# Running means of a pooled mixer: band matrices on TensorE, or doubling sums on GpSimd

**Profiler page.** How to read it: one execution, slowest core, us unless ns; L and a number is a source line. 1 busy time by engine, 2 the same in 40 slices (tenths; PEclk the granted TensorE clock), 3 DMA queues, 4 the chain that set the end, 5 groups by cost and what they waited for, 6 DMA issues and landing times.

```text
span 2015.7 us, 28031 instructions
## 1 busy us (share of the span) xinstructions
PE 1915.7 (95%) x10572; PEld 1178.9 (58%) x10573; DVE 886.9 (44%) x1400; ACT 722.0 (36%) x1190; POOL 587.7 (29%) x624
## 2 busy tenths in 40 slices
PE   5997999989999999999999989999999999999998
PEld 3975333323333333333333279888888898898887
DVE  2646211212111212111222166658797575577983
ACT  3552111111111111111111156655665456646662
POOL 2321544433424443254534304000332030001340
PEclk8998999999999999999999989999999999999999
DMA  9999899998998999999999955445456464563553
GB/s 356 321 378 404 345 422 422 422 422 355 421 422 330 422 422 422 358 419 422 422 422 422 415 175 197 145 155 190 157 188 209 153 201 136 166 209 127 190 198 112
DMA packets 186557, 608.39 MB, mean 302 GB/s; under 512 B 10504, under 2 KB 115236, under 8 KB 133512
## 3 DMA queue, kind: packets, MB, share of 16 engines
q1 hardware_dynamic: 180976, 585.14, 75.6%
q0 software_dynamic: 5280, 22.00, 3.1%
q10 hardware_dynamic: 224, 0.19, 0.0%
HBM read 606.22 MB, written 9.26 MB: 305 GB/s over the span
## 4 chain that ended last, share of the span: by engine, by line
PE 71%; DMA 18%; DVE 5%; ACT 2%; SPq 2%; issue 1%; POOL 0%; DVEq 0%
PE bank L931 21%; PE bank L1318 15%; PE bank L969 11%; PE bank L1343 8%; DMA ring<-in_w_down 7%; PE bank L971 5%; DMA ring<-in_w_gate_up 4%; DMA side<-in_w_gate_up 3%; PE bank L1270 2%; DMA consts<-in_w_gate_up 2%; PE bank L1283 1%; DMA probs<-in_w_in 1%; PE bank L1040 1%; SPq L765 1%; DMA qkv<-in_w_gate_up 1%
## 5 line engine op out<-in xcount | busy, mean ns | idle before, releaser
L1318 PE MATMUL bank<-ring,qkv 128*64 128x512 f32 x2240 | 494.3, 595 | 24.9 <-DMA ring<-in_w_gate_up 19.4
L1318 PEld LDWEIGHTS bank<-ring,qkv 128*64 128x64 f32 x2240 | 155.3, 137 | 345.7 <-issue 294.1
L1802 DVE TENSOR_TENSOR split<-ring,split 128x2048 fp32r<-128x2048 f32 x104 | 249.4, 2398 | 115.4 <-ACT split L2243 115.2
L969 PE MATMUL bank<-hT_both,split 128*128 128x512 f32 x800 | 281.3, 396 | 0.4 <-DVE split L1802 0.4
L1343 PE MATMUL bank<-ring,qkv 128*64 128x512 f32 x1120 | 252.9, 597 | 7.0 <-DMA ring<-in_w_down 6.5
L2243 ACT ACTIVATE split<-ring 128x2048 fp32r<-128x2048 f32 x104 | 199.2, 1916 | 131.3 <-PE bank L931 126.2
L971 PE MATMUL bank<-hT_both,split 128*128 128x256 f32 x800 | 224.2, 280 | 0.0
L1790 DVE SCALAR_TENSOR_TENSOR out_halves<-bank,small,out_halves 64x512 fp32r<-64x512 f32 x70 | 52.5, 750 | 347.8 <-ACT out_halves L2226 347.3
L2215 ACT ACTIVATE qkv<-qkv 128x512 f32<-128x512 f32 x35 | 22.1, 631 | 499.7 <-DVE qkv L1776 499.7
L1776 DVE TENSOR_SCALAR qkv<-bank 128x512 f32<-128x512 f32 x35 | 24.2, 692 | 401.7 <-PE bank L1318 401.7
L2559 POOL TENSOR_TENSOR gated_hi<-probs 128x512 fp32r<-128x512 f32 x22 | 31.0, 1411 | 491.9 <-ACT probs L2388 491.9
(11 more groups left out here) (382 smaller groups left out, 3070.9 us busy)
## 6 DMA issues: line engine op xcount, KB each, us to landing
ring<-in_w_down SPq DMA_DIRECT2D x150, 1024.0 KB, 18.0
ring<-in_w_gate_up SPq DMA_DIRECT2D x70, 1024.0 KB, 19.2
probs<-in_w_gate_up SPq DMA_DIRECT2D x62, 1024.0 KB, 19.4
ring<-in_w_in SPq DMA_DIRECT2D x56, 1024.0 KB, 5.4
ring<-in_w_up SPq DMA_DIRECT2D x44, 1024.0 KB, 5.1
qkv<-in_w_gate_up SPq DMA_DIRECT2D x31, 1024.0 KB, 22.8
consts<-in_w_gate_up SPq DMA_DIRECT2D x31, 1024.0 KB, 21.8
side<-in_w_gate_up SPq DMA_DIRECT2D x31, 1024.0 KB, 24.7
```

What stands on the lines that cost most here:

```text
L969: pe.matmul(b[:, :].rearrange("p (h t) -> p h t", h=2), w_high[:, k, rows], hT_both[:, :, k, :], start=(k == 0), stop=False, skip_group_ch ...
L1318: last = pe.matmul(hidden[q][CAP * j:CAP * j + CAP, :], xgT[:, k % 4, k // 4, :], unit_at(k)[:, c:c + 512], start=False, stop=(k == KC - 1 ...
L1802: dve.tensor_tensor(low, unit_at(u % RING_L), high.bitcast(F32), ALU.subtract).then_inc(low_done, 1)
```

**Old kernel.**

| | before |
|---|---|
| time, median of 3 runs | 2021.63 us (2017.45 to 2023.2) |
| span of the profiled execution | 2015.7 us |
| PE busy (TensorE matmul) | 1915.7 us, 95% |
| DVE busy (VectorE) | 886.9 us, 44% |
| ACT busy (ScalarE) | 722.0 us, 36% |
| POOL busy (GpSimd) | 587.7 us, 29% |
| chain that ended last, by engine | PE 71%, DMA 18%, DVE 5%, ACT 2% |

**Task.**

```python
POOL_WINDOWS = (2, 4, 8, 16)
def pool_mixer(u, w_pool, pool_scale):
    ...
    cs = jnp.concatenate([jnp.zeros((B, 1, POOL_WIDTH), jnp.float32), jnp.cumsum(uf, axis=1)], axis=1)
    t = jnp.arange(S)
    outs = []
    for g, w in enumerate(POOL_WINDOWS):
        sl = slice(g * POOL_GROUP, (g + 1) * POOL_GROUP)
        lo = jnp.clip(t - w // 2, 0, S)
        hi = jnp.clip(t + w - w // 2, 0, S)
        csg = cs[..., sl]
        mean = (csg[:, hi] - csg[:, lo]) / (hi - lo).astype(jnp.float32)[None, :, None]
        diff = (mean - uf[..., sl]).astype(u.dtype)
        outs.append(jnp.einsum('bsc,cd->bsd', diff, w_pool[g]))
    return jnp.concatenate(outs, axis=-1) * pool_scale
```

**Patch.** The two units pu0 and pu1 are projected with channels on the partitions and tokens along the free axis, and ScalarE copies them into a buffer with eight zero columns on either side of each group's 256 tokens. GpSimd adds shifted copies: pairs, then sums of 4, 8 and 16 tokens, for the groups that need them, multiplies each group's window sums by the reciprocals of the window lengths, and subtracts the tokens. TensorE's band products and ScalarE's four copies of their results are gone. The products with the mixer's weights stand behind the turning of q and k in TensorE's program, and their four copies behind those of qturn and kturn in ScalarE's.

```diff
-    bands = []
-    for st in range(TT):
-        for w in WINDOWS:
-            lo, hi = np.clip(t - w // 2, 0, T), np.clip(t + w - w // 2, 0, T)
-            s = (st * P + np.arange(P))[:, None]
-            mean = np.where((s >= lo) & (s < hi), np.float32(1.0) / (hi - lo).astype(np.float32), 0.0)
-            bands.append(mean - (s == t))
-    parts["bands"] = np.concatenate(bands, 1)
+    shares = []
+    for w in WINDOWS:
+        lo, hi = np.clip(t - w // 2, 0, T), np.clip(t + w - w // 2, 0, T)
+        shares.append(np.float32(1.0) / (hi - lo).astype(np.float32))
+    parts["shares"] = np.tile(np.concatenate([*shares, np.zeros(4 * T, np.float32)])[None, :], (P, 1))
...
@@ plan_layer @@
     project(IN2[3:EARLY])
-    for g in range(4):
-        p.tile(f"diff{g}")
+    for n in ("qturn0", "qturn1", "kturn"):
+        p.tile(n)
     for g in range(4):
         p.tile(f"pool{g}")
-    for n in ("qturn0", "qturn1", "kturn"):
-        p.tile(n)
     p.attention("a", lambda: project(IN2[EARLY:11]))
...
@@ views @@
-        pu = vc = v2(3072)
+        vc = v2(3072)
...
+        padded = htok_t[:, 0:4 * (T + 16)].rearrange("p (g t) -> p g t", g=4)
+        windowed = padded[:, :, 8:8 + T]
+        pair_sums, other_sums = (a.rearrange("p (g t) -> p g t", g=2) for a in (
+            htok_t[:, 4 * (T + 16):6 * (T + 16)], qkv[:, 3072:3072 + 2 * (T + 16)]))
...
@@ TensorE, a layer @@
                 for n in IN2[3:EARLY]:
-                    (split_project_T if n[0:2] == "qc" else split_project)(n)
-
-                read("pu0", "pu1")
-                pe.wait_ge(bands_in, 16)
-                for g in range(4):
-                    b = take(f"diff{g}")
-                    for st in range(TT):
-                        last = pe.matmul(b[:, 0:T], pu[:, st, g * P:g * P + P], bands[:, st, g, :], start=(st == 0),
-                                         stop=(st == TT - 1))
-                    tile(last)
-                pe.wait_ge(params_in, 16 * PARAMS_IN * (l + 1))
-                for g in range(4):
-                    b = take(f"pool{g}")
-                    read(f"diff{g}")
-                    tile(pe.matmul(b[:, 0:T], wpool[:, g, :], diffT[:, g, :], start=True, stop=True))
+                    split_project_T(n)
+
                 pe.wait_ge(rope_ready, seen(rope_ready))
                 for i in range(2):
                     b = take(f"qturn{i}")
@@ -1390,6 +1377,10 @@
                         last = pe.transpose(b[:, g * T + tt * P:g * T + tt * P + P],
                                             kdup[:, tt, g, :, :].rearrange("p c d -> p (c d)"), ident)
                 tile(last)
+                pe.wait_ge(params_in, 16 * PARAMS_IN * (l + 1))
+                pe.wait_ge(windows_done, 2 * (l + 1))
+                for g in range(4):
+                    tile(pe.matmul(take(f"pool{g}")[:, 0:T], wpool[:, g, :], diffT[:, g, :], start=True, stop=True))
                 read("qturn0", "qturn1", "kturn")
                 group = HEADS // A_KV
                 scores("a", qTa, lambda h, o: kTa[o:o + DH, h // group, :])
...
@@ ScalarE, a layer @@
-                copy("pu0", pu[:, :, 0:256])
+                copy("pu0", windowed[:, 0:2, :])
                 act.wait_ge(qk_means, seen(qk_means))
                 act.activation(qkms, qkms, ACT.Sqrt, scale=1.0 / DH, bias=eps).then_inc(roots, 1)
                 take_high(l, 6)
-                copy("pu1", pu[:, :, 256:512])
+                copy("pu1", windowed[:, 2:4, :])
                 views = dict(qc=qTc, kc=kTc, vc=vc)
                 for u in (5, 6):
                     take_high(l, u + 2)
                     projections([IN2[u]], views)
-                for g in range(4):
-                    copy(f"diff{g}", diffT[:, g, :], width=T)
+                for i in range(2):
+                    copy(f"qturn{i}", qTa[:, 2 * i:2 * i + 2, :], scale=QK_SCALE)
+                copy("kturn", kTa)
                 for g in range(4):
                     n = f"pool{g}"
                     await_full(n)
                     leave(act.activation(mixT[:, 4 + g, :], bank(n)[:, 0:T], ACT.Copy, scale=c_pool[:, g:g + 1]), n)
-                for i in range(2):
-                    copy(f"qturn{i}", qTa[:, 2 * i:2 * i + 2, :], scale=QK_SCALE)
-                copy("kturn", kTa)
                 exps(lambda: take_high(l, EARLY + 2))
...
@@ GpSimd @@
-            pool.dma_start(const("bands"), shape_table[:, bands_from:bands_from + bands_n]).then_inc(bands_in, 16)
+            pool.dma_start(const("shares")[:, 0:4 * T], shape_table[:, shares_from:shares_from + 4 * T]).then_inc(shares_in, 16)
...
+                pool.wait_ge(*full_l("h3", l))
+                for pad in (slice(0, 8), slice(8 + T, 16 + T)):
+                    last = pool.memset(padded[:, :, pad], 0.0)
+                own(last)
+                if l == 0:
+                    pool.wait_ge(shares_in, 16)
+                for i in range(2):
+                    pool.wait_ge(*emptied_l(f"pu{i}", l))
+                    source = padded[:, 2 * i:2 * i + 2, :]
+                    for step in range(2 * i + 2):
+                        w, to = WINDOWS[step], (pair_sums, other_sums)[step % 2]
+                        here = slice(max(step - 2 * i, 0), 2)
+                        n = T + 16 - w + 1
+                        own(pool.tensor_tensor(to[:, here, 0:n], source[:, here, 0:n], source[:, here, w // 2:w // 2 + n], ALU.add))
+                        if step >= 2 * i:
+                            own(pool.tensor_tensor(diffT[:, step, :], to[:, step - 2 * i, 8 - w // 2:8 - w // 2 + T],
+                                                   shares[:, step, :], ALU.mult))
+                        source = to
+                    pool.tensor_tensor(diffT[:, 2 * i:2 * i + 2, :], diffT[:, 2 * i:2 * i + 2, :],
+                                       windowed[:, 2 * i:2 * i + 2, :], ALU.subtract).then_inc(windows_done, 1)
 
                 pool.wait_ge(unit_done_l, l * N_UNITS + EARLY)
```

More of the change, by code:

```diff
@@ L156, in first_slots @@
 def first_slots():
-    at_bands, at_qkv, at_side, at_htok, at_tables, at_tables_2, at_probs, at_values = range(RING, RING + 8)
+    at_shares, at_qkv, at_side, at_htok, at_tables, at_tables_2, at_probs, at_values = range(RING, RING + 8)
     order = [*range(FIRST_OUT_1 + 2), *OUT_1[2:], *range(FIRST_OUT_1 + 2, LAST_OUT_1)]
@@ L162, in first_slots @@
     slots.update({u: (u - 10) % RING for u in range(10, 26)})
-    slots.update({26: at_bands, 27: at_qkv, 28: at_side, 29: at_htok, 30: 4, 31: 5, 32: 0, 33: 1, 38: 2, 39: 3,
-                  34: 4, 35: 5, 36: at_bands, 37: at_side})
+    slots.update({26: at_shares, 27: at_qkv, 28: at_side, 29: at_htok, 30: 4, 31: 5, 32: 0, 33: 1, 38: 2, 39: 3,
+                  34: 4, 35: 5, 36: at_shares, 37: at_side})
     turns, held_by, holds = {}, {}, {}
@@ L450, in build @@
         ident, ones = const("ident"), const("ones")
-        causal, bands = by_tile(const("causal")), const("bands").rearrange("p (s g t) -> p s g t", s=TT, g=4)
+        causal, shares = by_tile(const("causal")), const("shares")[:, 0:4 * T].rearrange("p (g t) -> p g t", g=4)
         eps, meansq, root, rstd, halves = little(1), little(TT), little(TT), little(TT), little(4)
@@ L471, in build @@
         hT1_hi, mix_lo = (gated_lo_rest_t[:, 0:KC * T].rearrange("p (k t) -> p k t", k=KC) for _ in range(2))
-        bands_from, bands_n = table_at["bands"]
-        hT1_lo = consts_r[:, bands_from:bands_from + bands_n].rearrange("p (k t) -> p k t", k=KC)
+        shares_from, shares_n = table_at["shares"]
+        hT1_lo = consts_r[:, shares_from:shares_from + shares_n].rearrange("p (k t) -> p k t", k=KC)
         mix_hi = hT_hi_t[:, :].rearrange("p (k t) -> p k t", k=KC)
@@ L533, in build @@
         in_block = mixT_t[:, 0:n_ranks * 2 * (BLOCKS + 1)].rearrange("p (r b) -> p r b", r=n_ranks)
-        staged_at = [probs_t[:, 0:UNIT], probs_t[:, UNIT:2 * UNIT], hT_t[:, :], const("bands"), staged_qkv, side[:, :]]
+        staged_at = [probs_t[:, 0:UNIT], probs_t[:, UNIT:2 * UNIT], hT_t[:, :], const("shares"), staged_qkv, side[:, :]]
         assert len(staged_at) == STAGED and all(a.shape[1] == UNIT for a in staged_at)
@@ L613, in build @@
         landed_staged = [sem(f"landed_staged{s}") for s in range(STAGED)]
-        bands_in, pick_ready = sem("bands_in"), sem("pick_ready")
+        shares_in, pick_ready = sem("shares_in"), sem("pick_ready")
         landed_l = [sem(f"landed_l{s}") for s in range(RING_L)]
@@ L641, in build @@
         conv_in, conv_ready, gelu_ready = sem("conv_in"), sem("conv_ready"), sem("gelu_ready")
+        windows_done = sem("windows_done")
         out_done, cond_in, bdown_in, neighbours_out = (sem(n) for n in ("out_done", "cond_in", "bdown_in", "neighbours_out"))
@@ L708, in first_unit @@
                 return unit_at(s)
-            return (const("bands"), qkv[:, 0:UNIT], side[:, :], htok_t[:, :], unit_at(8), unit_at(9), probs_t[:, 0:UNIT],
```

(3 more changed lines are left out.)

**Predicted.** One serial path over TensorE and ScalarE was taken to bound the layer where the change acts; 3.26 us in each of two layers, 6.5 us, less half a microsecond and a little not carried, gave 2016.0 us, range 2011.0 to 2023.0.

**Outcome.** The kernel became slower by 0.96%, where a gain of 0.28% was forecast.

A forecast was written before the change was run, and what follows sets the result against it.

The forecast's parts named there:

- ScalarE's order of copies sets when the scores start: Ahead of the scores: ScalarE, never long idle from the first band copy, sets their start, rather than TensorE's 3.62 us band products.
- the new order wins 3.26 us a layer, 6.5 us in all: Turned q and k are copied at about 1221.0 instead of 1224.26, 3.26 us earlier; two layers give 6.5 us.
- the shift carries through to the end of the layer: Behind the scores: projections keep TensorE busy, so the 3.26 us should reach the layer's end, less a little not carried.
- GpSimd is off the path as long as the sums are ready in time: Mixer sums on GpSimd: ready at 1217, before the mixer's products want them at about 1220, so off the path.
- VectorE may slow GpSimd: During GpSimd's sums: VectorE is busy and may slow GpSimd, with some microseconds in hand, not more.
- half a microsecond covers it: Allowance for VectorE slowing GpSimd during the sums: half a microsecond in all taken off the gain.
- the sums of the second half take 7.4 us: GpSimd's second half, input free at 1209.58: about 2,900 elements a partition at 1297 ns for 512, 7.4 us.
- The way to a slower time that was named: GpSimd at its masking rate: sums come at about 1227, TensorE waits ahead of the scores, some 2.3 us lost per layer, 2026 us.

**Why the prediction was wrong.**

The time was forecast at 2016.0 us, 0.28% faster, and it came out 0.96% slower [0.8, 1.13]. **The main cause is where the PSUM banks fell.** Moving the banks alone made the kernel before 0.84% slower. The changed kernel with its banks where they had been is 0.37% slower: GpSimd's sums cost 13.7 us by slowing VectorE, and the new order wins back 6.3. Taken by itself, this second cost is about as large as that of the banks.

In the plan of a layer the eight banks are taken in turn. The change takes four tiles out of that turn, so everything behind lies four banks further back, up to the MLP's second product, which always begins in bank 0. Counted from the plan, the MLP's last gate projection lay in banks 4 and 5 before and lies in 0 and 1 after. The second product therefore has to wait until VectorE has finished the convolution that reads that projection from its bank; in the kernel before it began after 0.28 us of idle time in the first layer. With the banks of the kernel before moved by four and nothing else changed, the time rose by 0.84% [0.64, 1.04], with 6.4 us of new waiting in each layer, as in the changed kernel; with four banks skipped in the changed kernel this waiting was gone and the loss fell from 0.96% to 0.37% [0.24, 0.49].

The wait costs more than its own length. Windows of the changed kernel around it, first layer (us, busy time by engine, then the granted TensorE clock as a share of full speed, DMA share, GB/s):

```profile
core 0: us, PE busy (x) PEld busy (x) DVE busy (x) ACT busy (x) POOL busy (x), PEclk, DMA share, GB/s
1529.00:1530.00 1.00, 0.64 (x4) 0.31 (x2) 0.53 (x2) 0.32 (x2) 0.92 (x2) 1.00 0.53 168
1530.00:1536.00 6.00, 0.00 (x0) 0.00 (x0) 5.59 (x8) 3.05 (x5) 2.07 (x2) 0.70 0.48 155
1536.00:1538.00 2.00, 1.91 (x5) 1.56 (x6) 2.00 (x1) 1.90 (x2) 1.21 (x1) 0.50 0.98 383
```

and TensorE's timeline there:

```profile
1536.09 0.77 PE L931 MATMUL bank<-split,gated_hi 128*128 128x512 f32 x1 [6.44 <-DVE probs L1849]
1536.65 0.63 PE L931 MATMUL bank<-split,gated_lo 128*128 128x512 f32 x1
...
1539.21 0.40 PE L931 MATMUL bank<-split,gated_lo 128*128 128x512 f32 x1
```

TensorE was idle for 6.44 us, the clock fell from 1.00 to 0.50 (of 2.4 GHz, so 1.2 GHz), and the first matmuls took 0.63 us each, until they took 0.40 from 1539.21 on. From the first of these matmuls to the first with the next weight unit it took 6.99 us (8.30 in the second layer), where it had taken 5.55 (5.53) in the kernel before: 4.2 us in all on top of the waiting. In the kernel before with only its banks moved it was 5.7, some 18 us together with the waiting, against the 17 us by which that kernel was slower.

Point by point:

- **That ScalarE's order of copies sets when the scores start, and that the new order wins 3.26 us a layer, 6.5 us in all: right in size, and nearly so in the path.** With the banks put back and GpSimd's sums left out, the scores started 2.9 us earlier in the first layer and 2.8 in the second, and the time fell by 0.31% [0.18, 0.45], 6.3 us. There the scores were held by the mixer's products, which now stand ahead of them on TensorE and had waited 1.33 us for a copy by ScalarE; the copies of the turned q and k had ended 0.6 us before the scores began.
- **That the shift carries through to the end of the layer, as TensorE is kept busy: the step that failed most.** The prediction looked at nothing behind the scores. The change took four tiles out of the rotation of the banks, and TensorE, forecast as busy to the layer's end, stood idle for 6.4 us ahead of the MLP's second product in each layer. Put back, the banks gave 12 us in the changed kernel; moved alone, they cost 17 us in the kernel before.
- **That GpSimd is off the path as long as the sums are ready in time, that VectorE may slow GpSimd, and that half a microsecond covers it: the second step that failed.** VectorE did slow GpSimd, but GpSimd's arithmetic also slowed VectorE, whose rotary passes stand ahead of the turning of q and k, and so on the path to the scores; TensorE waited 5.4 us for them in each layer. After this wait too the granted clock was 0.50, and the first eight matmuls of the turning took 1.97 us where they had taken 1.04. Leaving the sums out took the loss of 0.37% to a gain of 0.31%, so they cost 13.7 us of 2017.56, against the half microsecond allowed. The traces show the same: counted from the multiplication of q and k with `qkr`, the scores started 7.5 us later in the first layer and 6.1 in the second with the sums than without them.
- **That the sums of the second half take 7.4 us: too short.** They took from 1212.07 to 1221.65, 9.6 us, and could begin only 4.5 us after their input was copied (1207.57), as GpSimd was still at the first half.
- **The way to a slower time that was named, TensorE waiting for GpSimd's sums, 2026 us: did not occur.** The mixer's products waited for nothing, but that was luck: the sums were ready 17.8 us after the multiplication with `qkr`, and the products came only at 21.2, as the turning ahead of them was late by its own wait. With the sums left out the products started 15.4 us after it.

The trace of the kernel before already had the rows that show the second error, in the MLP of the first layer (timeline):

```profile
1528.22 1.30 POOL L2559 TENSOR_TENSOR gated_hi<-probs 128x512 fp32r<-128x512 f32 x1 [7.03 <-ACT probs L2388]
1528.71 0.88 DVE L1858 SCALAR_TENSOR_TENSOR probs<-bank,columns,probs 128x255 f32<-128x255 f32 x2
...
1530.96 1.30 POOL L2561 TENSOR_TENSOR gated_lo_rest<-probs,gated_hi 128x512 fp32r<-128x512 f32 x1
1531.10 3.31 DVE L1802 TENSOR_TENSOR qkv_low<-ring,qkv_low 128x2048 fp32r<-128x2048 f32 x1
...
1535.23 0.87 DVE L1858 SCALAR_TENSOR_TENSOR probs<-bank,columns,probs 128x255 f32<-128x255 f32 x2
1536.02 2.28 DVE L1802 TENSOR_TENSOR split<-ring,split 128x2048 fp32r<-128x2048 f32 x1
...
1536.91 2.56 POOL L2559 TENSOR_TENSOR gated_hi<-probs 128x512 fp32r<-128x512 f32 x1 [4.64 <-ACT probs L2388]
```

L1802 subtracts two operands in SBUF. Where it started first (1536.02) it took 2.28 us, and GpSimd's product behind it took 2.56 instead of 1.30. Where GpSimd had started first (1530.96) it was L1802 that took 3.31: GpSimd's rest, 1530.96 + 1.30 - 1531.10 = 1.16 us, and then about its own time. L1858, which reads one of its two tensors from PSUM, took 0.88 us beside GpSimd (1528.71) and 0.87 without it (1535.23). The Trainium skill says the same in SBUF — State Buffer, section Who interferes with whom: a VectorE instruction with two SBUF inputs contends with a GpSimd instruction that reads SBUF, since its second input comes through the read interface that the two share, and which of them issues first decides who blocks. The trace agrees with that rule in these rows, and in the rotary passes, all of them with two SBUF inputs, of which those of 128x640 went from 0.82 to 1.80 us.

**What to carry to other kernels.**

Where buffers or PSUM banks are given out in turn, taking tiles out moves every later one: compare which bank each later stage inherits and from whom, up to the next fixed point, before a gain is carried through; here one line that skips four banks was worth 12 us. Work that was moved to GpSimd was not free here, as VectorE ran passes with two SBUF operands on the path at the same time: look in the trace for the same VectorE instruction with and without GpSimd beside it, and price both engines by that. When a change is made of a removal, a reordering and a new load, run each alone: here they were worth +12 us, -6 us and +14 us.

**What the runs showed of the hardware.**

GpSimd's additions, products and subtractions stretched VectorE's passes of 128x320 from 487 to 1191 ns and those of 128x640 from 820 to 1800 ns, and GpSimd's own subtraction of 512 elements took 2670 ns where a product of that size elsewhere took 1293: both engines lose, and it was the loss on VectorE that reached the time. A TensorE idle for 6.44 us came back at a granted clock of 0.50 and took 0.63 us for matmuls that take 0.39 to 0.40 at 1.00; after 5.38 us of idling it came back at 0.50 too. In the two kernels of which each has one of the costs alone, the bank wait (0.84% [0.64, 1.04]) and the slowed VectorE less the gain of the new order (0.37% [0.24, 0.49]), the costs add up to 1.21%, against 0.96% [0.8, 1.13] for both together; whether that difference is more than the spread of the runs was not settled. In the changed kernel the wait at the MLP and the slower matmuls behind it come to some 17 us, and putting the banks back gave 12. A small part of the difference is the clock after the other wait: with the banks put back the mixer's eight products took 3.62 us in the first layer, at a granted clock of about 0.50, and 2.24 in the second, against 1.95 and 2.87 in the changed kernel, 1 us more in all. The rest stays open.
